# Where the weight sums of the seven-product FFN units are formed

## The diff under test

The S1 and S2 additions become two VectorE instructions per unit: S1 in place over a21, S2 into three 512-wide buffers that lie in `acc`, `t0` and `t1`. S3 and S4 become accumulating DMAs, issued by GpSimd, into second copies of a21 and a12 that the load brings along, so a unit's load is 1.5 MB instead of 1 MB. The copies a11 and S1 now share group B, and S2 is alone in group A.

```diff
-PRODUCT_GROUP = {"a11": "A", "S2": "A", "S1": "B", "S3": "C", "a22": "C", "a12": "D", "S4": "D"}
+PRODUCT_GROUP = {"S2": "A", "a11": "B", "S1": "B", "S3": "C", "a22": "C", "a12": "D", "S4": "D"}
-RAW_AT = {"a21": 0, "a11": 1, "a12": 2, "a22": 3}
-SUM_AT = {"S1": 4, "S2": 5, "S3": 6, "S4": 7}
+N_RAW = 6
+RAW_AT = {"a21": 0, "S1": 0, "S3": 1, "a22": 2, "a11": 3, "a12": 4, "S4": 5}
...
 # SyncE, ffn
-                    dst = wsum[:, 8 * (s % 2):8 * (s % 2) + 4, :]
+                    dst = wsum[:, N_RAW * (s % 2):N_RAW * (s % 2) + N_RAW, :]
...
 # ScalarE, ffn_hi
-                    act.wait_ge(f_ws, 4 * unit_of(l, s) + max(SUM_AT[n] - 3 for n in GROUP_OF[group] if n in SUM_AT))
+                    if group in ("A", "B"):
+                        act.wait_ge(f_ws, 2 * unit_of(l, s) + (2 if group == "A" else 1))
+                    else:
+                        act.wait_ge(f_s3 if group == "C" else f_s4, 16 * unit_of(l, s) + 16)
...
 # VectorE
+            def weight_sums(l, s):
+                n, u = P * pairs_of(s), unit_of(l, s)
+                dve.wait_ge(s_raw[s % 2], 8 * (((C_OI, C_END + N_S)[l] + s) - s % 2) + 16)
+                a21 = wsum[:, source_of(s, "a21"), 0:n]
+                dve.tensor_tensor(a21, a21, wsum[:, source_of(s, "a22"), 0:n], ALU.add).then_inc(f_ws, 1)
+                if s >= N_PLAIN + 2:
+                    dve.wait_ge(f_wlo, weights_done(l, s - 2, "A"))
+                if u:
+                    dve.wait_ge(f_s4, 16 * u)
+                dve.wait_ge(f_ws, 2 * u + 1)
+                dve.tensor_tensor(s2[s2_at(s)][:, 0:n], a21, wsum[:, source_of(s, "a11"), 0:n], ALU.add).then_inc(f_ws, 1)
...
                     if before[0] == "g" and s > N_PLAIN:
                         hidden(s - 1)
+                    if s != LATE and more:
+                        weight_sums(l, s + 1)
...
 # GpSimd, ffn
-                def weight_sums(s, names):
...
-                        pool.tensor_tensor(wsum[:, SUM_AT[name], 0:n], wsum[:, source_of(s, one), 0:n],
-                                           wsum[:, source_of(s, other), 0:n], ALU.add).then_inc(f_ws, 1)
+                def add_third(s):
+                    n, u = P * pairs_of(s), unit_of(l, s)
+                    pool.wait_ge(s_raw[s % 2], 8 * (((C_OI, C_END + N_S)[l] + s) - s % 2) + 16)
+                    if u:
+                        pool.wait_ge(f_s3, 16 * u)
+                    pool.dma_start(wsum[:, source_of(s, "S3"), 0:n], wsum[:, source_of(s, "a11"), 0:n],
+                                   accum_op=ALU.add).then_inc(f_s3, 16)
+                def add_fourth(s):
+                    n = P * pairs_of(s)
+                    pool.wait_ge(f_ws, 2 * unit_of(l, s) + 2)
+                    pool.dma_start(wsum[:, source_of(s, "S4"), 0:n], s2[s2_at(s)][:, 0:n],
+                                   accum_op=ALU.add).then_inc(f_s4, 16)
...
                 for s in range(N_PLAIN, N_S):
...
                     if s + 1 < N_S:
-                        weight_sums(s + 1, ("S3", "S4"))
+                        add_third(s + 1)
                     if STEPS[s - 1][0] == "g" and s != LATE:
                         hid_after(STEPS[s - 1][1])
+                    if s + 1 < N_S:
+                        add_fourth(s + 1)
                     last_output(s)
-                    if s + 2 < N_S:
-                        weight_sums(s + 2, ("S1", "S2"))
```

More of the change, by code:

```diff
@@ L97, in released, with plain_source @@
     return max(product_done(l, s, name) for name in ORDER if PRODUCT_GROUP[name] == group)
-RAW_AT = {"a21": 0, "a11": 1, "a12": 2, "a22": 3}
-SUM_AT = {"S1": 4, "S2": 5, "S3": 6, "S4": 7}
-GROUP_OF = {"A": ("a11", "S2"), "B": ("S1",), "C": ("a22", "S3"), "D": ("a12", "S4")}
-GROUP_SLOT = {"A": 0, "B": 6, "C": 2, "D": 4}
+N_RAW = 6
+RAW_AT = {"a21": 0, "S1": 0, "S3": 1, "a22": 2, "a11": 3, "a12": 4, "S4": 5}
+GROUP_OF = {"A": ("S2",), "B": ("S1", "a11"), "C": ("S3", "a22"), "D": ("a12", "S4")}
+GROUP_SLOT = {"A": 6, "B": 0, "C": 2, "D": 4}
 PLAIN_SLOT = {(0, "gate"): 4, (0, "up"): 0, (1, "gate"): 2, (1, "up"): 4, (2, "gate"): 0, (2, "up"): 2}
 def source_of(s, name):
-    return SUM_AT[name] if name in SUM_AT else RAW_AT[name] + 8 * (s % 2)
+    return RAW_AT[name] + N_RAW * (s % 2)
+PLAIN_BASE = (0, 8)
+PLAIN_AT = {"up": (0, 1), "gate": (2, 3)}
+def plain_source(s, group):
+    return [PLAIN_BASE[s % 2] + i for i in PLAIN_AT[group]]
 def slot_of(s, name):
     g = PRODUCT_GROUP[name]
-    return GROUP_SLOT[g] + sorted(source_of(s, n) for n in GROUP_OF[g]).index(source_of(s, name))
+    return GROUP_SLOT[g] + GROUP_OF[g].index(name)
 def pairs_of(s):
@@ L182, in build @@
     tb = at("tb", [P, 4, HT], F32, offset=TMP_OFF + 6 * TB)
+    s2 = [acc[:, 0:512], t0[:, 0:512], t1[:, 0:512]]
     ident = fixed("ident", [P, P], F32)
@@ L299, in build @@
         s_x = [sem(f"x{i}_loaded") for i in range(4)]
-        s_vec, s_ones, s_id, s_wa = sem("vec_loaded"), sem("ones_loaded"), sem("ident_loaded"), sem("wa_loaded")
+        s_vec, s_ones = sem("vec_and_wa_loaded"), sem("ones_and_ident_loaded")
         s_tables = sem("gla_tables_loaded")
@@ L309, in build @@
         f_whi, f_wlo, f_ws = sem("ffn_weights_hi"), sem("ffn_weights_lo"), sem("ffn_weight_sums")
+        f_s3, f_s4 = sem("third_sum_added"), sem("fourth_sum_added")
         f_tile, f_tk, f_sil = sem("ffn_tile_done"), sem("ffn_tile_taken"), sem("ffn_tile_silu")
@@ L372, in two_at, with s2_at, group_source @@
             return t[:, i, :].rearrange("p (b n) -> p b n", b=2)
+        def s2_at(s):
+            return 0 if s == N_PLAIN else 1 + s % 2
+        def group_source(s, group):
+            n = P * pairs_of(s)
+            if group == "A":
+                return s2[s2_at(s)][:, 0:n].rearrange("p (a n) -> p a n", a=1)
+            a, b = source_of(s, GROUP_OF[group][0]), source_of(s, GROUP_OF[group][-1])
+            return wsum[:, a:b + 1:b - a, 0:n]
         def mt(m):
@@ L409, in ffn @@
                         sp.wait_ge(f_wlo, chunk_done(l, s - 2))
-                    dst = wsum[:, 8 * (s % 2):8 * (s % 2) + 4, :]
-                    if step[0] == "g":
-                        sp.dma_start(dst, io[f"w_g{l}"][step[1]]).then_inc(s_raw[s % 2], 16)
+                    dst = wsum[:, N_RAW * (s % 2):N_RAW * (s % 2) + N_RAW, :]
+                    if s < N_PLAIN:
+                        a = PLAIN_BASE[s % 2]
+                        sp.dma_start(wsum[:, a:a + 4, :], io[f"w_p{l}"][s]).then_inc(s_raw[s % 2], 16)
+                    elif step[0] == "g":
+                        sp.dma_start(dst, io[f"w_g{l}"][step[1] - N_PLAIN]).then_inc(s_raw[s % 2], 16)
                     elif step[1] == 0:
@@ L418, in _ @@
             sp.dma_start(vec[:], io["vec"]).then_inc(s_vec, 16)
-            sp.dma_start(wa_raw[:], io["w_a"]).then_inc(s_wa, 16)
+            sp.dma_start(wa_raw[:], io["w_a"]).then_inc(s_vec, 16)
             for q in range(4):
@@ L423, in _ @@
                 load(c, c, io["w_e"], c, W_FULL)
-            for dst, name, s in ((ones, "ones", s_ones), (ident, "ident", s_id), (reset, "reset", s_tables),
+            for dst, name, s in ((ones, "ones", s_ones), (ident, "ident", s_ones), (reset, "reset", s_tables),
                                  (wgb, "wgb", s_tables), (gs, "gs", s_tables), (poolw, "poolw", s_tables),
@@ L490, in root @@
                 act.activation(rstd[:, NP_:T], ax[3][:, 72:72 + NS], ACT.Copy).then_inc(s_rstd, 1)
-            act.wait_ge(s_wa, 16)
+            act.wait_ge(s_vec, 32)
             act.activation(wa_hi[:], wa_raw[:], ACT.Copy).then_inc(s_wah, 1)
-            act.wait_ge(s_vec, 16)
             for m in range(KT):
@@ L585, in ffn_hi @@
                 if s < N_PLAIN:
-                    slot, first, step = PLAIN_SLOT[s, group], 8 * (s % 2) + (group == "gate"), 1 if group == "gate" else 3
+                    slot, at_ = PLAIN_SLOT[s, group], plain_source(s, group)
                     act.wait_ge(s_raw[s % 2], 8 * (((C_OI, C_END + N_S)[l] + s) - s % 2) + 16)
@@ L591, in ffn_hi @@
                         act.wait_ge(f_tile, 2 * N_PLAIN * l + {(1, "up"): 1, (2, "gate"): 2, (2, "up"): 3}[s, group])
-                    src, n = wsum[:, first:first + step + 1:step, :], 2
+                    src, n = wsum[:, at_[0]:at_[1] + 1:at_[1] - at_[0], :], 2
                 else:
@@ L597, in ffn_hi @@
                         act.wait_ge(f_p, released(l, s - 1, group))
-                    at_ = sorted(source_of(s, name) for name in GROUP_OF[group])
-                    act.wait_ge(f_ws, 4 * unit_of(l, s) + max(SUM_AT[n] - 3 for n in GROUP_OF[group] if n in SUM_AT))
-                    slot, n = GROUP_SLOT[group], len(at_)
-                    src = wsum[:, at_[0]:at_[-1] + 1:max(at_[-1] - at_[0], 1), 0:P * pairs_of(s)]
+                    if group in ("A", "B"):
+                        act.wait_ge(f_ws, 2 * unit_of(l, s) + (2 if group == "A" else 1))
+                    else:
```

(48 more changed lines are left out.)

## What the kernel has to compute

```python
def swiglu(h, w_gate, w_up, w_down):
    return (jax.nn.silu(h @ w_gate) * (h @ w_up)) @ w_down

x = x + y                                   # y: the mixer
x = x + swiglu(rms_norm(x, norm_ffn[i]), w_ffn_gate[i], w_ffn_up[i], w_ffn_down[i])
```

## The kernel as it stood

| what | value |
|---|---|
| median of 3 runs | 1570.74 us |
| profiled execution: time, span | 1571.69 us, 1570.2 us |
| busy: TensorE, VectorE, ScalarE, GpSimd | 1438.6, 1153.8, 665.4, 795.7 us |
| stretch 400 to 645 us (units): TensorE, VectorE, ScalarE, GpSimd busy | 218.22, 203.76, 112.84, 181.08 us |
| the same stretch: granted TensorE clock | 0.95 |
| stretch 700 to 1150 us (mixer of the second layer): TensorE busy | 442.99 us |
| weight sums on GpSimd (L1703) | 248 instructions, 397.0 us, mean 1608 ns |
| split of 128x2048 weights on VectorE in the mixers (L963) | 42 instructions, mean 2318 ns |
| share of the chain that ended last: TensorE, VectorE, GpSimd, ScalarE | 56%, 20%, 8%, 5% |

### One profiled run, no edit

How to read it: one execution, slowest core, us unless ns; L and a number is a source line. 1 busy time by engine, 2 the same in 40 slices (tenths; PEclk the granted TensorE clock), 3 DMA queues, 4 the chain that set the end, 5 groups by cost and what they waited for, 6 DMA issues and landing times.

```text
span 1570.2 us, 27623 instructions
## 1 busy us (share of the span) xinstructions
PE 1438.6 (92%) x11044; PEld 1378.3 (88%) x11044; DVE 1153.8 (73%) x1242; ACT 665.4 (42%) x975; POOL 795.7 (51%) x623
## 2 busy tenths in 40 slices
PE   6999997888899889999999999989997888998887
PEld 6989997888899888998989989879997887998887
DVE  6663569888888888475574764865389889888877
ACT  4432334444444444345263452553144444544443
POOL 5011258768877876103023030132268677868864
PEclk9999998999999999999999999999998999999998
DMA  6221121223223222545254362442221232222221
GB/s 225 81 94 52 56 80 54 72 90 108 81 82 108 81 81 91 213 141 201 81 208 147 112 216 94 173 162 81 80 81 54 81 108 82 81 82 106 82 81 55
DMA packets 34200, 166.52 MB, mean 106 GB/s; under 512 B 3776, under 2 KB 10192, under 8 KB 20272
## 3 DMA queue, kind: packets, MB, share of 16 engines
q1 hardware_dynamic: 23712, 126.90, 22.7%
q0 software_dynamic: 10384, 38.16, 6.9%
HBM read 140.46 MB, written 24.59 MB: 105 GB/s over the span
## 4 chain that ended last, share of the span: by engine, by line
PE 56%; DVE 20%; issue 9%; POOL 8%; ACT 5%; DMA 2%; DVEq 0%; ACTq 0%; POOLq 0%; SPq 0%
PE ps L1894 32%; DVE fwlo L1195 9%; PE ax L2205 6%; PE ps L2205 6%; POOL wsum L1703 3%; ACT fwhi L602 2%; PE ax L2304 2%; DMA wsum<-in_w_g 2%; DVE yb L1276 2%; POOL tb L1714 1%; DVE x L1291 1%; PE ax L2313 1%; DVE vw L1270 1%; DVE g_lo L1207 1%; PE ax L2286 1%
## 5 line engine op out<-in xcount | busy, mean ns | idle before, releaser
L1703 POOL TENSOR_TENSOR wsum<-wsum 128x512 f32<-128x512 f32 (+1 forms) x248 | 397.0, 1608 | 131.7 <-DVE fwlo L1195 97.2
L1195 DVE TENSOR_TENSOR fwlo<-wsum,fwhi 128x1024 fp32r<-128x1024 f32 (+3 forms) x260 | 393.5, 1521 | 64.3 <-ACT fwhi L602 63.7
L602 ACT ACTIVATE fwhi<-wsum 128x1024 fp32r<-128x1024 f32 (+3 forms) x260 | 239.6, 930 | 183.7 <-PE ax L2205 86.8
L2205 PE MATMUL ax<-hc_hi,fwhi 128*128 128x260 f32 x560 | 170.9, 305 | 62.6 <-DVE vw L1270 26.2
L2205 PEld LDWEIGHTS ax<-hc_hi,fwhi 128*128 128x128 f32 x560 | 113.4, 203 | 71.1 <-DVE fwlo L1195 50.4
L2205 PE MATMUL ax<-hc_hi,fwlo 128*128 128x260 f32 x560 | 166.8, 298 | 0.0
L2205 PE MATMUL ax<-hc_lo,fwhi 128*128 128x260 f32 x560 | 166.4, 297 | 0.0
L1838 POOL DMA_DIRECT2D out_ret_s<-sring x32 | 17.9, 559 | 280.1 <-DVE sring L1414 220.8
L1894 PE MATMUL ps<-hb_hi,whi 128*128 128x260 f32 x736 | 151.3, 287 | 0.0
L2205 PE MATMUL ps<-hc_hi,fwhi 128*128 128x260 f32 x504 | 143.8, 285 | 8.2 <-DVE vw L1270 8.2
L474 ACT ACTIVATE whi<-raw 128x2048 fp32r<-128x2048 f32 x42 | 80.3, 1911 | 161.8 <-PE ps L1894 155.4
(11 more groups left out here) (352 smaller groups left out, 3964.3 us busy)
## 6 DMA issues: line engine op xcount, KB each, us to landing
wsum<-in_w_g SPq DMA_DIRECT2D x44, 1024.0 KB, 4.8
raw<-in_w_oi SPq DMA_DIRECT2D x24, 1024.0 KB, 4.8
wsum<-in_w_c SPq DMA_DIRECT2D x16, 1024.0 KB, 4.8
sring<-in_ret_in POOLq DMA_DIRECT2D x32, 512.0 KB, 4.8
out_ret_s<-sring POOLq DMA_DIRECT2D x32, 512.0 KB, 3.0
raw<-in_w_e SPq DMA_DIRECT2D x8, 1024.0 KB, 4.8
raw<-in_w_oo SPq DMA_DIRECT2D x8, 1024.0 KB, 4.7
wsum<-in_w_d SPq DMA_DIRECT2D x8, 768.0 KB, 4.7
```

The costliest lines, as they stand in the source:

```text
L602: act.activation(fwhi[:, slot:slot + n, 0:P * pairs_of(s)], src, ACT.Copy).then_inc(f_whi, 1)
L1195: dve.tensor_tensor(fwlo[:, slot:slot + n, 0:P * pairs_of(s)], src, fwhi[:, slot:slot + n, 0:P * pairs_of(s)].bitcast(F32), ALU.subtract). ...
L1703: pool.tensor_tensor(wsum[:, SUM_AT[name], 0:n], wsum[:, source_of(s, one), 0:n], wsum[:, source_of(s, other), 0:n], ALU.add).then_inc(f_w ...
L2205: ins = pe.matmul(big[s % 2][:, bank, 0:HT], (fwhi, fwlo)[a][:, slot_of(s, name), P * p_:P * p_ + P], (high, low)[b][:, slot, operand, :], ...
```

## A guess before measuring

TensorE was taken as the longest engine in the units, waiting 72.8 us for VectorE over 62 units. Most of that wait goes: 62 units times 1.0 us is 62 us, giving 1509 us, range 1475 to 1568 us.

## Timing with the edit

New time over old: 0.9725, so faster.

The changed kernel takes 1526.99 us (median of 4 runs, 1525.05 to 1528.02) against 1570.53 us; the ratio is 0.9725, 95% interval 0.9708 to 0.9742. The profiled execution took 1526.92 us with a span of 1525.4 us.

What follows compares the result with a forecast made beforehand.

Steps and rivals of the forecast that it cites:

- 62 units times 1.0 us: TensorE's wait for VectorE in the units: most of it goes, 1.0 us in each unit, 62 us in all.
- the step that the forecast named and let pass: Fourth sum before buffer release: DMA landing 4.8 us after issue, about 5 us ahead and behind, just fits 10.8 us.
- The slow case of the prediction: In every unit, the accumulating DMA lands 8 us after issue, pacing units at about 13 us: about 1635 us; slower 0.15.

## Afterwards

### Why the prediction was right, and where its terms were off

The forecast was 1509 us, a gain of 61.7 us; the gain was 43.5 us, with 1526.99 us inside the range of 1475 to 1568 us. (A unit is one block product; "g" units work on gate and up columns, "d" units on down columns. A split makes the high and low parts of a weight operand; vw is a sum of products that VectorE adds up.)

The main cause of the gain is that GpSimd no longer adds weights while VectorE works. The forecast said that a 128x1024 split would fall from about 1.7 us to 1.16 us; it fell from 1780 to 1247 ns in the mean of 174, and VectorE came out 85 us less busy although it took over two additions per unit. Four additions per unit put back on GpSimd, on data that nobody uses, brought the split to 1572 ns and the kernel to 1704 us; memory sets of 1462 ns in their place left the split at 1247 ns and the kernel at 1530 us. So it is not GpSimd's time that counts but that its additions hold VectorE's instructions with two inputs in SBUF (vw, with one of its inputs in PSUM, kept its 0.69 us beside them). The size of the gain isn't proved by the run with the additions put back, which lost four times as much. Nearer to it are two other runs of the changed kernel: with S3 and S4 added by GpSimd instead of by DMAs it took 1576.8 us, and with S3 and S4 left out altogether 1496.7 us, so two GpSimd additions per unit cost 80 us, in which the wait for S3 and S4 themselves is contained. Moving only S1 and S2 to VectorE thus bought nothing; the opposite half, DMAs for S3 and S4 with S1 and S2 still on GpSimd, was not tried. The new grouping of a11, S1 and S2 alone, put into the old kernel, gave 6 us.

The forecast priced each of the two new additions at 0.6 us; they took 682 and 895 ns, so VectorE gave back about 0.4 us per unit less than counted. That did not decide: in the "g" units the gain was 1.15 us, more than the 1.0 us of the forecast.

The term that was mis-sized is "62 units times 1.0 us". It took one gain for all units from two "g" units. The 38 "g" units gave 43.6 us, the 22 measured "d" units 1.3 us in all, where 22 us were counted. About half of what is missing there comes from the step that the forecast named and let pass: that the fourth sum's DMA, taken as 4.8 us after a transfer of twice its size, "just fits". In the "d" units about 7 us passed from its issue to the split that needs it, because it was issued 1.7 us after a 1.5 MB load and landed only once that load had; where no load ran it landed in 3.3 us. There the loop of load, sums, DMA, splits and next load sets the pace, 22.1 us for two units. With the DMA at 4.8 us the loop would be about 20 us (an estimate: 22.1 less 2.2), less than the 20.9 us that two such units take without this DMA, so with that price the step would indeed have fitted. With this one DMA left out the kernel took 1497.9 us, 29 us less than the changed kernel, and the forecast would have been passed: the "d" units then gave 11.4 us and the "g" units 60.4 us. For the other half of what is missing in the "d" units the runs show no single cause: before the change TensorE was idle 18.6 us in all 22 "d" units, less than the 22 us counted, and without this DMA it was still idle 12.1 us there, 8.5 us of it waiting for vw.

The slow case of the prediction, that the DMA lands after 8 us and paces every unit at 13 us, came in a milder form: it paced the middle "d" units, eight of the 22, at about 11.0 instead of 10.4 us, and each border from "g" to the last "d" units took 17.8 us before, 20.1 us after and 16.5 us without the DMA. (The sum of that case is loose: 62 us lost would give 1633 us, not 1635 us.)

What the forecast did not count: the wait of TensorE for vw stayed (35.7 to 34.7 us). S1, S2 and the split of S2 now stand ahead of vw in VectorE's queue, which was not tested by itself, and S4's DMA is about half of that wait, since without the DMA it is 18.5 us. And that the "g" units beat the forecast's 1.0 us is in part luck. In their stretches TensorE's idle time fell by 26.2 us (59.4 to 33.2 us), 0.7 us a unit, which is the kind of gain that was forecast; the other 17.4 us are a shorter busy time (414.8 to 397.4 us), at a granted clock of 0.99 instead of 0.96, for which the forecast had no term. What part of that busy time is the clock was not separated.

### What to carry to other kernels

When VectorE's two-input instructions run longer than their size explains, look at what GpSimd does at that moment: an addition there cost VectorE time in this kernel, and moving two of the four weight sums gave nothing (1576.8 us), where moving all four gave 43.5 us. Before a sum is handed to a DMA, follow the buffer that it completes round its whole loop, price the DMA from rows in which a load runs beside it, counted from when that load was issued, and price each kind of unit by itself. An experiment that leaves out one DMA at a time says at once which of them is on the path: here 29 us for S4, and about 1 us, no more than the spread, for S3.

### What the runs showed of the hardware that was not expected

GpSimd memory sets did not slow VectorE's splits (1247 ns with and without 224 sets of 1462 ns), while additions of similar length, 1683 ns, did (1572 ns). A VectorE addition with one input from PSUM was not touched either: vw took 0.69 us before and after, and also with the four additions per unit put back on GpSimd.

An accumulating DMA of 256 KB from SBUF to SBUF landed 3.3 us after issue where no load was running, and beside a 1.5 MB load about 8 us after that load's issue: 6.5 to 7.0 us when it was issued 1.5 to 1.8 us behind the load, about 4.2 us when it was issued 3.6 us behind it. Without S4's DMA the loads themselves landed in 6.5 instead of 6.9 us. By the fit in the Trainium skill, "DMA: Bandwidth & Descriptors", section "Anatomy of one DMA — SWDGE (gpsimd) path", 2.0 us and the bytes at 436 GB/s, such a transfer is estimated at 2.6 us; all times measured here are longer. Its issue held GpSimd for 0.87 us, against 0.53 us for the plain 512 KB loads of the mixer.
